# Expert tiles of a two-layer mixture-of-experts step: gate and up as products of standing weights, no drains, one activation table

**Trace summary.** One profiled execution on the slowest core, in us unless ns is written; L12 is line 12 of the kernel. 1 busy time (PEld: TensorE's weight loads), 2 busy tenths in 40 slices (PEclk: granted clock), 3 DMA queues, 4 the chain that ended last, 5 costly groups with the idle time before them and its releaser, 6 DMA issues.

```text
span 2513.4 us, 20974 instructions
## 1 busy us (share of the span) xinstructions
PE 2190.6 (87%) x7874; PEld 1291.4 (51%) x7874; DVE 1129.3 (45%) x1701; ACT 395.5 (16%) x861; POOL 190.1 (8%) x208
## 2 busy tenths in 40 slices
PE   6989898899994799999289898989999938999981
PEld 5656654577752344444066475545777424444430
DVE  3476967644323222332234778766443232232223
ACT  2211232200011000101112122331000210010011
POOL 0420022100001000000100101210000010000001
PEclk9998988799997899999699898888999969999995
DMA  6842100112112588887350121010131036888863
GB/s 248 246 131 101 70 1 8 81 51 101 67 67 95 219 320 319 320 321 267 126 217 34 78 78 70 0 55 34 58 127 67 34 126 259 319 314 323 320 242 131
DMA packets 44587, 379.82 MB, mean 151 GB/s; under 512 B 4838, under 2 KB 5094, under 8 KB 26316
## 3 DMA queue, kind: packets, MB, share of 16 engines
q1 hardware_dynamic: 30028, 326.13, 34.9%
q0 software_dynamic: 9856, 35.66, 4.6%
q10 hardware_dynamic: 4608, 16.78, 1.6%
HBM read 319.29 MB, written 59.26 MB: 151 GB/s over the span
## 4 chain that ended last, share of the span: by engine, by line
PE 48%; issue 19%; DVE 13%; PEld 11%; DMA 3%; ACT 2%; POOL 2%; PEldq 1%; POOLq 0%; SPq 0%; DVEq 0%; ACTq 0%
PE psum L561 23%; PE psum L572 12%; PEld psum L927 7%; PEld psum L941 3%; DVE arena L1413 3%; DVE arena L1403 2%; PE psum L755 2%; PE psum L551 2%; PE psum L927 1%; PE psum L583 1%; PE psum L741 1%; PE psum L801 1%; PEld psum L915 1%; PE psum L941 1%; PEldq L943 1%
## 5 line engine op out<-in xcount | busy, mean ns | idle before, releaser
L561 PE MATMUL psum<-arena,ring 128*128 128x288 f32 x2944 | 731.5, 411 | 2.6 <-issue 1.1
L561 PEld LDWEIGHTS psum<-arena,ring 128*128 128x128 f32 x2944 | 563.1, 192 | 169.0 <-issue 13.6
L927 PE MATMUL psum<-ring,arena 128*128 128x512 f32 x1024 | 454.3, 602 | 3.3 <-DVE arena L1660 2.8
L572 PE MATMUL psum<-ring,arena 128*128 128x512 f32 x768 | 337.4, 595 | 2.6 <-DVE arena L1534 2.6
L927 PEld LDWEIGHTS psum<-ring,arena 128*128 128x128 f32 x1024 | 195.3, 193 | 241.7 <-issue 238.1
L941 PE MATMUL psum<-ring,arena 128*128 128x512 f32 x512 | 229.6, 602 | 16.8 <-DMA ring<-in_w_down 16.3
L572 PEld LDWEIGHTS psum<-ring,arena 128*128 128x128 f32 x768 | 144.3, 191 | 183.6 <-issue 183.6
L1645 DVE TENSOR_SCALAR arena<-arena 128x512 f32<-128x512 f32 x32 | 13.6, 426 | 498.4 <-ACT arena L1165 498.4
L941 PEld LDWEIGHTS psum<-ring,arena 128*128 128x128 f32 x512 | 96.5, 194 | 128.5 <-issue 128.5
L551 PE MATMUL psum<-const,arena 128*128 128x128 f32 (+4 forms) x512 | 74.7, 295 | 97.0 <-DVE arena L1257 65.1
L1526 DVE RECIPROCAL arena<-arena 128x288 f32<-128x288 f32 x64 | 125.0, 1953 | 2.2
(11 more groups left out here) (260 smaller groups left out, 1868.1 us busy)
## 6 DMA issues: line engine op xcount, KB each, us to landing
ring<-in_w_dense SPq DMA_DIRECT2D x32, 2048.0 KB, 7.9
ring<-in_w_gate SPq DMA_DIRECT2D x32, 2048.0 KB, 7.7
ring<-in_w_up SPq DMA_DIRECT2D x32, 2048.0 KB, 7.6
ring<-in_w_down SPq DMA_DIRECT2D x32, 2048.0 KB, 8.6
arena<-slot_in SPq DMA_DIRECT2D x32, 512.0 KB, 8.3
slot_out<-arena ACTq DMA_DIRECT2D x32, 512.0 KB, 8.1
slot_in<-zero POOLq DMA_DIRECT2D x24, 512.0 KB, 11.7
out<-arena SPq DMA_DIRECT2D x5, 2048.0 KB, 6.3
```

Source lines behind the costliest of these rows:

```text
L561: last = W.matmul(b.ap[:, 0:HALF], w[:, k, cc * P:cc * P + P], rhs[:, k, half * HALF:(half + 1) * HALF], start=(k == 0), stop=(k == lhs_k ...
L572: last = W.matmul(b.ap[0:rows(t), :], src[:, k, tok(t)], win(name)[:, k, :], start=(k == 0), stop=(k == KD - 1))
L927: last = W.matmul(bk[which], xsT[:, s, k, :], w[:, k, :], start=(k == 0), stop=(k == KD - 1))
```

**Old kernel.**

- time, median of 3 runs: 2511.21 us (2507.61 to 2513.68)
- profiled execution: its own time: 2515.42 us
- profiled execution: span: 2513.4 us
- TensorE matmul busy (PE): 2190.6 us, 87% of the span
- TensorE weight load busy (PEld): 1291.4 us, 51%
- VectorE busy (DVE): 1129.3 us, 45%
- ScalarE busy (ACT): 395.5 us, 16%
- mean granted TensorE clock: 0.92 of full speed
- chain of waits that ended last: PE 48%, issue 19%, DVE 13%, PEld 11%, DMA 3%, ACT 2%, POOL 2%
- expert stage, 980 to 1020 us: PE busy 38.83 of 40 us, clock 1.00, DMA share 0.86, 318 GB/s

**Reference program.**

```python
def hier_moe(h, w_rg, w_re, w_gate, w_up, w_down):
    ...
    flat_e = (gidx[:, None] * EXP_PER_GROUP + top_i).reshape(-1)
    flat_w = wts.reshape(-1)
    order = jnp.argsort(flat_e)
    tok = order // TOP_K
    gs = jnp.bincount(flat_e, length=N_EXPERTS).astype(jnp.int32)
    xs = t[tok]
    act = jax.nn.silu(lax.ragged_dot(xs, w_gate, gs)) * lax.ragged_dot(xs, w_up, gs)
    out = lax.ragged_dot(act, w_down, gs) * flat_w[order][:, None].astype(t.dtype)
    y = jnp.zeros_like(t).at[tok].add(out)
    return y.reshape(b, l, d)

def layer(x, ...):
    h = rmsnorm(x, ln1_g)
    proj = h @ w_in
    ...
    m = jax.nn.sigmoid(g_ret) * ret_y + jax.nn.sigmoid(g_ssd) * ssd_y
    x = x + m @ w_o
    x = x + hier_moe(rmsnorm(x, ln2_g), w_rg, w_re, w_gate, w_up, w_down)
    ...
```

**Change tried.** Gate and up take blocks of 128 x 128 of the weights as the standing side and the turned rows as the moving side of 128 columns, so the product comes out with D_FF on the partitions; silu(gate) * up is written straight into the tile that the down product takes as its standing side. The second turning, its copy on ScalarE and the tile `fa` are gone. The down product of tile j follows in tile j, after the rows of tile j + 1 are turned. ScalarE takes the exponential of gate once gate is done, while up is multiplied. Down weights are ordered at the head of a tile's transfers, the first ones before the rows are ready. The drains after the dense units and in the expert stage are gone: the transfers wait on the semaphores of the last products. ScalarE loads one table set, with Ln and Exp, once at the start, by hand.

```diff
@@ -333,7 +333,7 @@
         gf = T(D_MODEL)
         xrow = T(2, D_MODEL)
         xsT = T(2, KD, P)
-        fe, fa, aT, fo = T(D_FF), T(2, D_FF), T(2, 4, P), T(2, D_MODEL)
+        fe, aT, fo = T(D_FF), T(2, D_FF), T(2, D_MODEL)
         T = Carve(arena, D_MODEL, tmp0)
         got = T(2 * NT, D_MODEL)
 
...
@@ -383,8 +382,14 @@
             s, n = ring_slot(name)
             pe.wait_ge(slot_loaded[s], 16 * (n + 1))
 
-        def unit_done(ins, name):
-            ins.then_inc(slot_used[ring_slot(name)[0]], 1)
+        def last_product(name, bank, key):
+
+            plan["last", name] = (bank, key)
+
+        def slot_read(eng, no):
+
+            bank, key = plan.get(("last", UNITS[no][0]), (0, None))
+            banks[bank].wait(eng, key)
 
         def win(name):
             return ring[:, ring_slot(name)[0], :].rearrange("p (k n) -> p k n", k=KD)
...
@@ -468,7 +472,10 @@
                     sp.dma_start(xrow[:, s, :], slot_in[bass.ds(j * P, P), :]).then_inc(xrow_in[s], 16)
 
                 def load_expert(which, e_no, j):
-                    sp.wait_ge(slot_used[MOE_SLOT[which]], j + (PHASE_USES[which] + 1))
+                    if isinstance(j, int) and j == 0:
+                        slot_read(sp, len(UNITS) - RING + which)
+                    else:
+                        sp.wait_ge((gate_done, up_done, down_ok)[which], j)
                     m = (w_gate, w_up, w_down)[which]
                     sp.dma_start(ring[:, MOE_SLOT[which], :], m[L, e_no]).then_inc(slot_loaded[MOE_SLOT[which]], 16)
 
@@ -482,31 +489,36 @@
                         load_expert(1, e, j)
 
                     pair(first, expert(first))
+                    load_expert(2, expert(first), first)
                     signal("rows_ready").wait(sp, "all")
                     load_rows(first, 0, first - 1 if first else None)
                     load_rows(first + 1, 1, first if first else None)
+                    def ahead(j, s, e, e_next, last=False):
+
+                        if not isinstance(j, int) or j > first:
+                            load_expert(2, e, j)
+                        pair(j + 1, e_next)
+                        if not last:
+                            load_rows(j + 2, s, j + 1)
+
                     if first == 0:
-                        with sp.Fori(0, (count - 2) // 2) as t2:
+                        for s in range(2):
+                            ahead(s, s, s, s + 1)
+                        with sp.Fori(0, (count - 4) // 2) as t2:
                             for s in range(2):
-                                j = t2 * 2 + (first + s)
-                                pair(j + 1, j + 1)
-                                load_rows(j + 2, s, j + 1)
-                                load_expert(2, j, j)
-                        peeled = range(first + count - 2, first + count)
+                                j = t2 * 2 + (2 + s)
+                                ahead(j, s, j, j + 1)
+                        ahead(count - 2, 0, count - 2, count - 1, last=True)
                     else:
-                        peeled = range(first, first + count)
-                    for j in peeled:
-                        if j + 1 < first + count:
-                            pair(j + 1, expert(j + 1))
-                        if j + 2 < first + count:
-                            load_rows(j + 2, j % 2, j + 1)
-                        load_expert(2, expert(j), j)
+                        for j in range(first, first + count - 1):
+                            ahead(j, j % 2, expert(j), expert(j + 1), last=j == first + count - 2)
+                    load_expert(2, expert(first + count - 1), first + count - 1)
 
                 load_tiles(0, MAIN, lambda j: j)
 
                 sp.wait_ge(x_T, 1)
                 sp.wait_ge(x_Tc, 2)
-                sp.wait_ge(act_Tc, 1)
+                sp.wait_ge(acted, 1)
                 late = [signal(n).sem for n in LATE]
                 for s in [x.sem for x in signals.values() if x.sem not in late] + [b.full for b in banks] + [b.free for b in banks]:
                     sp.sem_clear(s)
...
@@ -585,10 +597,6 @@
                         if k == KD - 1:
                             pair[i].filled(last)
 
-            def done(name):
-
-                W.drain().then_inc(slot_used[ring_slot(name)[0]], 1)
-
             with pe.Fori(0, DEPTH) as L:
 
                 for t in range(NT):
...
@@ -907,67 +915,52 @@
                 def turn_rows(s, j, half_j):
 
                     pe.wait_ge(xrow_in[s], half_j * 16 + 16)
-                    if not isinstance(j, int) or j > 1:
-                        pe.wait_ge(act_Tc, j - 1)
-                    elif j == 1:
-                        pe.wait_ge(x_Tc, 1)
+                    if not isinstance(j, int) or j > 0:
+                        pe.wait_ge(x_Tc, j)
                     for i in range(KD):
                         last = W.transpose(bk[2 + i // 4][:, (i % 4) * P:(i % 4 + 1) * P], xrow[:, s, i * P:(i + 1) * P], C("ident"))
                     last.then_inc(x_T, 1)
 
-                def gate_up_mm(s, j):
-
-                    pe.wait_ge(x_Tc, j + 1)
-                    if not isinstance(j, int) or j > 0:
-                        pe.wait_ge(acted, j)
-                    for which in range(2):
-                        weights(which, j)
-                        w = ring[:, MOE_SLOT[which], :].rearrange("p (k n) -> p k n", k=KD)
+                def gate_or_up(which, s, j):
+
+                    if which == 0:
+                        pe.wait_ge(x_Tc, j + 1)
+                        if not isinstance(j, int) or j > 0:
+                            pe.wait_ge(acted, j)
+                    weights(which, j)
+                    w = ring[:, MOE_SLOT[which], :].rearrange("p (k n) -> p k n", k=KD)
+                    for c in range(4):
                         for k in range(KD):
-                            last = W.matmul(bk[which], xsT[:, s, k, :], w[:, k, :], start=(k == 0), stop=(k == KD - 1))
-                        if which == 0:
-                            last.then_inc(slot_used[MOE_SLOT[0]], 1)
-                    last.then_inc(gate_up, 1)
-                    W.drain().then_inc(slot_used[MOE_SLOT[1]], 1)
+                            last = W.matmul(bk[which][:, c * P:(c + 1) * P], w[:, k, c * P:(c + 1) * P], xsT[:, s, k, :],
+                                            start=(k == 0), stop=(k == KD - 1))
+                    last.then_inc((gate_done, up_done)[which], 1)
 
                 def down_mm(s, j):
 
-                    pe.wait_ge(act_Tc, j + 1)
+                    pe.wait_ge(acted, j + 1)
                     pe.wait_ge(out_ok, j + 1)
                     weights(2, j)
                     w = ring[:, MOE_SLOT[2], :].rearrange("p (k n) -> p k n", k=4)
                     for h in range(2):
                         for k in range(4):
-                            last = W.matmul(bk[4 + 2 * s + h], aT[:, s, k, :], w[:, k, h * 512:(h + 1) * 512], start=(k == 0), stop=(k == 3))
+                            last = W.matmul(bk[4 + 2 * s + h], aT[:, s, k * P:(k + 1) * P], w[:, k, h * 512:(h + 1) * 512], start=(k == 0), stop=(k == 3))
                     last.then_inc(down_ok, 1)
-                    W.drain().then_inc(slot_used[MOE_SLOT[2]], 1)
-
-                def turn_act(s, j, more=True):
-
-                    pe.wait_ge(acted, j + 1)
-                    if more:
-                        pe.wait_ge(x_Tc, j + 2)
-                    for i in range(4):
-                        last = W.transpose(bk[2][:, i * P:(i + 1) * P], fa[:, s, i * P:(i + 1) * P], C("ident"))
-                    last.then_inc(act_T, 1)
 
                 def multiply_tiles(first, count):
-                    last = first + count - 1
+
+                    def tile(s, j, nth, last=False):
+                        for which in range(2):
+                            gate_or_up(which, s, j)
+                        if not last:
+                            turn_rows(1 - s, j + 1, nth)
+                        down_mm(s, j)
+
                     turn_rows(0, first, first // 2)
-                    gate_up_mm(0, first)
-                    turn_rows(1, first + 1, first // 2)
-                    turn_act(0, first)
+                    tile(0, first, first // 2)
                     with pe.Fori(0, (count - 2) // 2) as t2:
                         for q in range(2):
-                            s, j = 1 - q, t2 * 2 + (first + 1 + q)
-                            gate_up_mm(s, j)
-                            turn_rows(1 - s, j + 1, t2 + (first // 2 + 1))
-                            down_mm(1 - s, j - 1)
-                            turn_act(s, j)
-                    gate_up_mm(1, last)
-                    down_mm(0, last - 1)
-                    turn_act(1, last, more=False)
-                    down_mm(1, last)
+                            tile(1 - q, t2 * 2 + (first + 1 + q), t2 + (first // 2 + 1))
```

(73 more changed lines are left out.)

**Forecast.** TensorE was taken to set the pace in the expert stage. Savings of 28 (steady tiles), 29 (first tiles), 2 (last tile), 16 (table loads) and 5 us (dense drains) sum to 80 us, giving 2431 us, range 2405 to 2462.

**Outcome.** The kernel now needs 3.8% less time.

The changed kernel takes 2414.78 us (median of 4 runs, 2412.53 to 2417.45), the kernel before 2512.44 us beside it. The ratio is 0.9615, with a 95% interval of 0.9596 to 0.9634: 3.9% faster, 98 us. The profiled execution has a span of 2410.6 us against 2513.4 us.

A forecast was written before the change was run, and what follows sets the result against it.

The forecast's parts named there:

- 59 us forecast: Expert stages: 28 us from 30 tile steps, 29 us from first-tile waits, 2 us from the last tile.
- 21 us: Outside the expert stages: 16 us from table loads and 5 us from drains in the dense stages.
- no gain and at most a small loss: Gate and up with standing weights: loads hide, 128 records of 128 columns take 13.7 to 14.4 us.
- The strongest way to be slower: Gate and up: loads no longer hide, 0.22 us a record, some 13.5 us a tile, about 2860 us; slower overall 0.06.
- 22.1 us, 0.95 us less: Expert tile period, from 23.06 us to near 22.1 us; over 30 tile steps about 28 us.
- turning the rows as just long enough to cover the last multiply: Expert tile: turning the rows, 1.06 us, just covers the last multiply of 0.69 us and its hand-overs.
- The first tile waited 8.2 us for its down weights, which were ordered late: First tile of each layer: this wait and 6.5 us for the activation both go, about 29 us.
- 5 us for the dense stages at 0.2 us each: Drains removed from the dense stages: about 26 times 0.2 us, 5 us.
- 16 us forecast: Table loads removed: 13 us for five open pairs and 3 us for the recurrent stages.
- five pairs of loads as open: Table loads at layer starts, final norm and last norm before routing: not hidden under TensorE's work, 13 us.

**Why the prediction held in its total, and which steps missed.**

The change took 98 us off 2512 us, and 80 us were forecast (2431 us, measured 2414.8 us). The direction, the range and the kind of gain in the steady tile held. One wait was placed wrongly, the table loads and the drains were priced too low, and the expert stages came near their forecast because errors offset each other. By the stage times of the profiled executions the expert stages gave 57.3 us against 59 us forecast, and everything else 45.5 us against 21 us.

**The main cause.** TensorE sets the pace in every stage but the boundaries, and its gate, up, down and dense products are as many multiplications as before. The gain is idle time of TensorE, 79 us less of it, and the second turning. Single parts put back into the changed kernel cost: drains in the expert tiles 34 us, automatic table loads 27 us, the down product one tile late 14 us, drains behind the dense units 8 us. The standing form of gate and up costs 17 us, since the kernel was faster by that with the weights moving and no second turning. The whole is 98 us, so leaving out the second turning with its waits is worth 98 - 34 - 27 - 14 - 8 + 17 = 32 us, if the parts add up. This last part comes from the sum and was not run alone, and the errors of all the medians leave it uncertain by about 20 us. The stage times narrow it: of the 57.3 us saved in the expert stages the drains are 29.8 us and the order of down 15.4 us, the standing form cost 17.2 us, and 29 us are left for the second turning with its waits. The trace of the kernel before agrees: 32 turnings with 0.49 or 0.70 us from their start to the next product are 19 us, and the two waits of a first tile for its activation are 13 us. The parts do not add up exactly: in the dense stages loads and drains put back cost 34.6 us by the stage times, where 30.9 us were saved.

**Standing weights, "no gain and at most a small loss": right.** The price of 0.112 us a record came from eight short groups of the same shape in the retention stage. In the long run it is 14.29 us for 128 records, 0.112 us each, and 0.56 us more than the 13.73 us of 32 records of 512 columns without a drain. So the sum's zero for this step was 18 us too good over 32 tiles; it did not show in the total, since the drains in the same tiles cost more than that. The strongest way to be slower was that the loads would not hide in a long run, at 0.22 us a record; it did not happen. The trace of the changed kernel shows 466.9 us of weight loads beside 467.4 us of products in the 4096 records of gate and up. The Trainium skill, "TensorE: Matmul & The Clock Gate", section "The mechanism" of part 3, says that a weight load overlaps products in flight only when the row group differs, and the sentence above that names the background weight buffer as another way. By the first rule alone records over whole blocks would be serial, and this trace contradicts that; it fits the second.

**The steady tile, "22.1 us, 0.95 us less": right in kind, a little large.** It measured 22.35 us, 0.7 us less. Changed one at a time, the drains are 1.0 us of a tile; the second turning was about 0.6 us in the timeline. Against that stand the standing form with 0.56 us and down in its own tile with 0.32 us, which leaves 0.7 us. The last is the step that failed: the forecast had taken turning the rows as just long enough to cover the last multiply, but down started 1.09 us after the turning, right behind the multiply, and with down put back one tile late after 0.87 us; the period was then 22.03 us. That exp, add and reciprocal run under up is what lets down follow in its own tile at all: with exp waiting for up, each tile grew by 7.5 us, 5.2 us of wait and the rest mostly lower clock.

**"The first tile waited 8.2 us for its down weights, which were ordered late": wrong place, right size.** The forecast had these waits go because the first down weights were ordered early. The list of waits says two times, 8.2 us at the longest, and that fits either end of a layer. The timeline of the kernel before shows it at 1207.91 us, ahead of the last down product of layer 1, for a transfer ordered at 1199.09 us, when the down product ahead had ended. Ordering the first down weights early does not cure it. With the down product put back one tile late and the first down weights still early, the wait was back (18.1 us in two) and the expert stages were 7.7 us longer each. What cures it is that gate and up stand between the last two down products.

**The clock, not in the sum.** The kernel before ran at the lower level, 1.2 GHz (a granted clock of 0.50 from 1208 to 1212 us), behind these waits: the last down product of layer 1 took 9.41 us instead of 7.10, and gate and up behind the 6.55 us wait of the first tile took 16.02 us instead of 13.90. So the two waits of layer 1, 14.7 us, cost 4.4 us more, and those of layer 2 3.3 us more (9.04 us instead of 7.10 and 15.30 instead of 13.90). That is why the expert stages gave 57 us, near the 59 us of the forecast (28 + 29 + 2), although 30 steady tiles gave 21 us and not 28: the near hit is luck.

**Drains: mis-sized.** The forecast counted 5 us for the dense stages at 0.2 us each, and gave the expert tiles' drains no term of their own. In the expert tiles a drain costs 0.5 to 0.9 us, 34 us in all and the largest of the parts that were run alone; in the dense stages about 0.3 us at each of 32 places, 8 us by the medians and 10 us by the stage times.

**Table loads: mis-sized, 16 us forecast, 27 us measured.** The forecast counted five pairs of loads as open and 3 us for the rest. More lie open: in each layer TensorE also waited in line 632 of the retention stage (4.7 us, now 3.2 us) and for ScalarE's copies of the turned sample state (4.7 us, now 2.4 us). The dense stages grew by 12.1 us each with the loads back. The Trainium skill, "ScalarE: Activation LUTs", section "What ACT_TABLE_LOAD costs", gives 1.28 us for the load and 1.38 us for a drain, 2.66 us a switch; its section on table sets says that one set holds both exp and ln. The trace agrees with the 1.28 us and with the set, but not with the drain: with the loads placed automatically again, one ahead of the second layer began at 1210.68 us and the activation behind it at 1211.98 us, 1.30 us in all.

**Not settled.** Between the layers the kernel saved 7.8 us (46.66 us before, 38.85 us now), which no term of the forecast covers beyond a pair of table loads. With the loads placed automatically again the boundary was 39.85 us, 1.0 us more. In the other kernels of this study it lay between 37.31 us (drains in the dense stages) and 42.56 us (drains in the expert tiles). What sets it was not isolated, nor were the 5 us a layer of the table loads that belong to no wait named here.

**What to carry to other kernels.**

A wait in a list has no place: look in the timeline which tile it belongs to before saying what cures it, and look at the product behind it, since a wait of 5 to 8 us of TensorE here cost 1.4 to 3.1 us more through the clock. Where a drain only frees a buffer, a semaphore on the last product can take its place, and each drain in a tile of 22 us cost about 0.5 us or more. Choosing the standing side so that a product comes out in the layout that the next one wants made the product 4% longer here (14.29 against 13.73 us), which is about what the turning had cost (0.49 to 0.70 us). In a steady tile that trade alone gives next to nothing; it paid because the hand-over went too, with the first tile's wait of 6.5 us in each layer: 29 us gained less 17 us for the form, by the stage times.

**What the runs showed of the hardware.**

- A float32 product of 128 x 128 x 128 leaves two records and takes 0.112 us a record, in runs of 128 records as in runs of 8, with a fresh weight load for every record; the load's own record is 0.19 us long and is hidden.
- A drain of TensorE took 0.39 us between two products of 128 records with 288 columns, and 0.5 to 0.9 us between products of an expert tile, though nothing waited on it.
- After TensorE had stood still for 5.2 us at a granted clock of 0.99, the next product began at 0.50 and took 10.1 us instead of 7.1 us.
- The weight transfers moved 328 GB/s at a DMA share of 0.90 in a stretch of the changed kernel, and with the period cut to 21.79 us still nothing waited for them.

The window behind that last point (the changed kernel, layer 1):

```profile
833.00:855.00 22.00, 21.95 (x153) 18.10 (x152) 6.45 (x6) 1.67 (x3) 0.00 (x0) 1.00 0.90 328
```
